# A rearranged beginning of a two-layer decoder trunk, with five repeated products on TensorE

**Profiler page.** The page is one execution under the profiler, slowest core; times in us unless marked ns, Lnnn a source line. Parts: engine busy times, 40 slices in busy tenths (PEclk is TensorE's granted clock), DMA queues, the critical chain, the costliest instruction groups (busy, mean ns, idle before and its releaser), DMA issues.

```text
span 1432.4 us, 21858 instructions
## 1 busy us (share of the span) xinstructions
PE 1382.6 (97%) x8152; PEld 1204.8 (84%) x8152; DVE 774.3 (54%) x1356; ACT 497.5 (35%) x766; POOL 165.7 (12%) x207
## 2 busy tenths in 40 slices
PE   2799999999999999999999999999999999999997
PEld 2688989888988888888899999998898888888887
DVE  7874757574586455664355545455566432344333
ACT  4423232313343212332236454545435321243220
POOL 8232424150000000000001101010000000000000
PEclk9899999999999999999999999999999999999998
DMA  9243433331265446562314221221123332323211
GB/s 378 96 176 120 144 118 119 118 104 60 74 230 182 175 176 229 184 217 81 109 60 145 63 89 61 94 68 53 53 89 103 90 101 88 102 89 94 97 59 59
DMA packets 47223, 169.95 MB, mean 119 GB/s; under 512 B 5024, under 2 KB 7200, under 8 KB 46384
## 3 DMA queue, kind: packets, MB, share of 16 engines
q1 hardware_dynamic: 46544, 164.73, 33.9%
q10 hardware_dynamic: 608, 4.23, 0.8%
HBM read 166.81 MB, written 2.13 MB: 118 GB/s over the span
## 4 chain that ended last, share of the span: by engine, by line
PE 90%; DVE 6%; ACT 2%; issue 1%; DMA 1%; POOL 0%; POOLq 0%; DVEq 0%; SPq 0%; ACTq 0%
PE bank L725 22%; PE bank L726 21%; PE bank L727 21%; PE bank L816 3%; PE bank L818 3%; PE bank L817 3%; PE bank L891 3%; PE bank L1101 2%; PE bank L1071 1%; PE bank L1087 1%; PE bank L910 1%; DVE modf L1294 1%; DVE wlo L1255 1%; DVE scr L1230 1%; PE bank L1124 1%
## 5 line engine op out<-in xcount | busy, mean ns | idle before, releaser
L350 ACT ACTIVATE whi<-raw 128x1024 fp32r<-128x1024 f32 x204 | 215.3, 1055 | 262.2 <-PE bank L727 252.2
L1255 DVE TENSOR_TENSOR wlo<-raw,whi 128x1024 fp32r<-128x1024 f32 x204 | 251.2, 1245 | 17.4 <-ACT whi L350 17.4
L668 POOL TENSOR_TENSOR rst<-ssq,mhalf 128x8 f32<-128x8 f32 (+2 forms) x29 | 42.3, 1469 | 1122.7 <-DVE ssq L1203 937.2
L1503 DVE TENSOR_TENSOR scr<-scr 128x512 f32<-128x512 f32 x64 | 44.3, 691 | 125.0 <-ACT scr L498 125.0
L725 PE MATMUL bank<-h1hi,whi 128*128 128x512 f32 (+1 forms) x288 | 107.3, 373 | 0.8 <-DVE h1lo L1235 0.7
L725 PE MATMUL bank<-h3hi,whi 128*128 128x512 f32 (+1 forms) x288 | 106.9, 371 | 0.8 <-DVE h3lo L1235 0.6
L726 PE MATMUL bank<-h1lo,whi 128*128 128x512 f32 (+1 forms) x288 | 107.3, 373 | 0.0
L725 PE MATMUL bank<-a1hi,whi 128*128 128x512 f32 (+1 forms) x288 | 106.6, 370 | 0.0
L726 PE MATMUL bank<-a1lo,whi 128*128 128x512 f32 (+1 forms) x288 | 106.5, 370 | 0.0
L727 PE MATMUL bank<-a1hi,wlo 128*128 128x512 f32 (+1 forms) x288 | 106.5, 370 | 0.0
L726 PE MATMUL bank<-h3lo,whi 128*128 128x512 f32 (+1 forms) x288 | 106.4, 369 | 0.0
(11 more groups left out here) (250 smaller groups left out, 3190.8 us busy)
## 6 DMA issues: line engine op xcount, KB each, us to landing
raw<-stream SPq DMA_DIRECT2D x208, 512.0 KB, 4.1
mring<-mod_rows SPq DMA_DIRECT2D x80, 512.0 KB, 3.5
modf<-mod_rows SPq DMA_DIRECT2D x8, 1024.0 KB, 18.1
fb<-negf ACTq DMA_DIRECT2D x4, 1024.0 KB, 6.0
x<-x_t SPq DMA_DIRECT2D x2, 1024.0 KB, 6.9
out_t<-x SPq DMA_DIRECT2D x8, 256.0 KB, 2.2
cb<-c_row SPq DMA_DIRECT2D x1, 512.0 KB, 4.0
wf<-w_forget SPq DMA_DIRECT2D x1, 512.0 KB, 4.3
```

The costliest lines, as they stand in the source:

```text
L350: S.activation(whi[:, j, :], raw[:, j, :], ACT.Copy).then_inc(w_hi, 1)
L668: G.tensor_tensor(rst[:, at:at + n], ssq[:, at:at + n], mhalf[:, 0:n], ALU.pow).then_inc(done, 1)
L1255: V.tensor_tensor(wlo[:, j, :], raw[:, j, :], whi[:, j, :].bitcast(F32), ALU.subtract).then_inc(w_lo, 1)
L1503: V.tensor_tensor(scr[j % 2][:, :], scr[j % 2][:, :], scr[j % 2][:, :], ALU.mult).then_inc(ff_sq, 1)
```

**Timings so far.**

| | us |
|---|---|
| time, median of 3 runs | 1434.14 (1430.69 to 1434.73) |
| the profiled execution: its time, its span | 1434.17, 1432.4 |
| TensorE busy over the span | 1382.6 (97%) |
| one group of sums for the mean (four tiles of 128 tokens) | 1.84 |
| GpSimd's root | 1.94 |
| the root's spread over the partitions, start and length | 20.68, 2.07 |
| first product of the first quad, start | 28.30 |
| pitch of that quad's products at first, and later | 0.43, 0.23 |
| splitting subtraction of VectorE (128 x 512), with GpSimd silent | 0.75 |

**Reference program.**

```python
def rmsnorm(x, w):
    return x * lax.rsqrt(jnp.mean(x * x, axis=-1, keepdims=True) + EPS) * w

c_act = jax.nn.silu(c)
mod = c_act @ w_mod[i] + b_mod[i]                      # 6 x 1024 per layer
sh1, sc1, g1, sh2, sc2, g2 = jnp.split(mod, 6, axis=-1)
h = rmsnorm(x, norm1_w[i]) * (1 + sc1) + sh1
proj = h @ w_in                                        # of the mixer
x = x + g1 * mixer(proj)
```

**Change tried.** x is loaded in four pieces and the rows of w_mod one by one, between the weights of the first quad. c comes as a column of the parameters; TensorE spreads silu(c) into PSUM, where VectorE reads it, and ScalarE copies it to SBUF for GpSimd. The squares of x are shared between ScalarE and VectorE, and TensorE adds up the four sums of pairs. The bias of the shift enters its dot product as a start value. VectorE makes only x times the root (a tile of its own, xn); ScalarE applies gain and shift and rounds the high part, and VectorE subtracts. One of the first four low parts of the weights goes from GpSimd to VectorE. Masks 4 to 7 are built after the scale products, in a tile of their own. On TensorE two float32 products of the identity with the first tile of x follow the sums and three follow the spread; their result in bank 4 is overwritten.

```diff
-            for j in range(4):
-                weight(0, j)
-            for k in range(2, KT):
-                first_rows(k)
+            for k in range(KT):
+                first_rows(KT + k)
+                if k < 2:
+                    weight(0, 2 * k)
                 first_rows(k)
+                if k < 2:
+                    weight(0, 2 * k + 1)
...
+            def upper_0(k):
+
                 act.wait_ge(h_t, k + 1)
-                S.activation(h0[0][:, k, :], scr[k % 2][:, :], ACT.Identity,
-                             bias=mod[:, SH1 + k:SH1 + k + 1]).then_inc(h_hi, 1)
...
+                S.activation(scr[k % 2][:, :], xn[:, k, :], ACT.Identity, scale=gain[:, k:k + 1],
+                             bias=mod[:, SH1 + k:SH1 + k + 1]).then_inc(h_32, 1)
+                act.wait_ge(h_32, k + 1)
+                S.activation(h0[0][:, k, :], scr[k % 2][:, :], ACT.Copy).then_inc(h_hi, 1)
...
             root(n_var, 1, TT, n_rst)
-            for j in range(4):
+            pool.wait_ge(w_lo, 1)
+            for j in range(1, 4):
                 lo(0, j)
-            pool.wait_ge(cact, 1)
-            for k in range(SHARED, KT):
-                pool.wait_ge(modf_in[k], 16)
+            pool.wait_ge(cb_in, 2)
+            for k in range(SCALES, KT):
+                pool.wait_ge(modf_in[KT + k], 16)
                 G.tensor_tensor(modf[:, KT + k, :], modf[:, KT + k, :], cb[:, :], ALU.mult).then_inc(scale_mul, 1)
+            for lv in range(4, MASKED):
+                mask(lv)
...
+            def warm(n):
+
+                for _ in range(n):
+                    PE.matmul(ps[4][:, :], ident[:, :], x[:, 0, :], start=True, stop=True)
...
             pe.wait_ge(consts, 1)
+            spread_c()
             norm_0()
+            warm(2)
+            spread_0()
+            warm(3)
...
+            for i in range(4):
+                dve.wait_ge(x_in[i], 16)
+                if i >= 2:
+                    dve.wait_ge(sq0_used, i - 1)
+                b = (sqb, acc)[i % 2][:, :]
+                link(V.tensor_tensor(b, x[:, 2 * i + 1, :], x[:, 2 * i + 1, :], ALU.mult))
+                dve.wait_ge(sq0, i + 1)
+                V.tensor_tensor(b, b, scr[i % 2][:, :], ALU.add).then_inc(add0, 1)
...
+            def row_dot(m):
+
+                dve.wait_ge(modf_in[m], 16)
+                return V.tensor_tensor_reduce(out=modf[:, m, :], in0=modf[:, m, :], in1=c_bank[:, :], scale=1.0,
+                                              scalar=par[:, C_BMOD + m:C_BMOD + m + 1] if m < KT else 0.0,
+                                              op0=ALU.mult, op1=ALU.add, accum_out=mod[:, m:m + 1])
...
             eps_var(NORM0_BANKS[0][:, 0:TT], TT).then_inc(n_var, 1)
-            first_dots(1)
+            lower(0, 0)
+            row_dot(SH1).then_inc(h_t, 1)
+            link(row_dot(SC1 + 1))
+            first_gain(1, mod[:, SC1 + 1:SC1 + 2])
             dve.wait_ge(n_bc, 1)
-            dve.wait_ge(masked, 1)
...
+            normed_0(0).then_inc(x_n, 1)
+            for k in range(1, KT):
+                normed_0(k).then_inc(x_n, 1)
+                if k == 1:
+                    lower_0(0)
+                row_dot(SH1 + k).then_inc(h_t, 1)
+                if k > 1:
+                    lower_0(k - 1)
+                if k + 1 < SCALES:
+                    link(row_dot(SC1 + k + 1))
+                    first_gain(k + 1, mod[:, SC1 + k + 1:SC1 + k + 2]).then_inc(s_g, 1)
+                elif k + 1 < KT:
+                    dve.wait_ge(scale_sum, k + 2 - SCALES)
+                    first_gain(k + 1, mod[:, SC1 + k + 1:SC1 + k + 2]).then_inc(s_g, 1)
+            lower_0(KT - 1)
```

More of the change, by code:

```diff
@@ L38 @@
 C_N1, C_N2, C_FIN, C_LB, C_GN, C_QN, C_KN, C_BF, C_BMOD = 0, 16, 32, 40, 64, 65, 66, 67, 68
-C_ALL = C_BMOD + 96
+C_C = C_BMOD + 96
+C_ALL = C_C + 8
 SH1, SC1, G1, SH2, SC2, G2 = (8 * i for i in range(6))
@@ L43, with build @@
 SPLITS = 10
-def build(nc, x_t, c_row, stream, mod_rows, w_forget, params, out_t):
+SCALES = 3
+def build(nc, x_t, stream, mod_rows, w_forget, params, out_t):
     keep = ExitStack()
@@ L64, in build @@
         dots = sb("dots", [P, 4], F32)
+        csil = sb("csil", [P, KT], F32)
         qkw = sb("qkw", [P, 1], F32)
@@ L82, in build @@
         lbc = sb("lbc", [P, 6 * KT], F32, layer0)
+        mtmp = sb("mtmp", [P, P], F32, layer0)
         hg = ExitStack()
@@ L87, in build @@
         modf = sb("modf", [P, 2 * KT, D], F32, head0)
+        xn = sb("xn", [P, KT, T], F32, head0)
         head0.close()
@@ L120, in build @@
         fscr = nc.dram_tensor("negf", [HEADS, T], F32).ap()
-        ps = [keep.enter_context(nc.psum_tensor(f"bank{i}", [P, T], F32)) for i in range(8)]
+        c_bank = keep.enter_context(nc.psum_tensor("bank01", [P, 2 * T], F32))
+        ps = [c_bank[:, T * i:T * i + T] for i in range(2)]
+        ps += [keep.enter_context(nc.psum_tensor(f"bank{i}", [P, T], F32)) for i in range(2, 8)]
         raw_in = [sem(f"raw_in{i}") for i in range(4)]
@@ L127, in build @@
         pe_blk = sem("pe_blk")
-        x_in = [sem(f"x_in{i}") for i in range(2)]
-        par_in, wf_in, c_in = (sem(n) for n in ("par_in", "wf_in", "c_in"))
-        modf_in = [sem(f"modf_in{i}") for i in range(KT)]
+        x_in = [sem(f"x_in{i}") for i in range(4)]
+        par_in, wf_in = sem("par_in"), sem("wf_in")
+        modf_in = [sem(f"modf_in{i}") for i in range(2 * KT)]
         mod_in = [sem(f"mod_in{i}") for i in range(2)]
@@ L135, in build @@
         masked = sem("masked")
-        cact = sem("cact")
+        cact, c_bc, cb_in = sem("cact"), sem("c_bc"), sem("cb_in")
+        sq0, add0, sq0_used = sem("sq0"), sem("add0"), sem("sq0_used")
         scale_mul, scale_sum = sem("scale_mul"), sem("scale_sum")
@@ L145, in build @@
         n_sum, n_var, n_rst, n_bc = (sem(n) for n in ("n_sum", "n_var", "n_rst", "n_bc"))
+        h_32, x_n, s_g = sem("h_32"), sem("x_n"), sem("s_g")
         h_t, h_hi, h_lo = (sem(n) for n in ("h_t", "h_hi", "h_lo"))
@@ L167, in build @@
         out_t_ready, out_done = sem("out_t_ready"), sem("out_done")
-        SHARED = 3
         TH = T // 2
@@ L176, in build @@
         UPD_AT = [0, 12, 20, 30, 42, 50]
-        SQ_AT = {1: 8, 2: 20, 3: 30, 4: 42}
-        ADD_AT = {1: 7, 2: 16, 3: 23, 4: 32}
+        SQ_AT = {1: 0, 2: 12, 3: 22, 4: 34}
+        ADD_AT = {1: 0, 2: 9, 3: 16, 4: 25}
         SUMS_BANK = {1: (0, 6), 2: (2, 3), 3: (0, 6), 4: (2, 3)}
@@ L283, in _, with first_rows @@
         def _(sp):
-            sp.dma_start(cb[:, :], c_row.partition_broadcast(P)).then_inc(c_in, 16)
             sp.dma_start(par[:, :], params).then_inc(par_in, 16)
[L286 to L292, removed]
+            for i in range(4):
+                sp.dma_start(x[:, 2 * i:2 * i + 2, :], x_t[:, 2 * i:2 * i + 2, :]).then_inc(x_in[i], 16)
+            def first_rows(m):
+                sp.dma_start(modf[:, m, :], mod_rows[m]).then_inc(modf_in[m], 16)
             def weight(quad, j):
@@ L302, in modulation @@
                              ).then_inc(mod_in[s], 16)
-            first_rows(0)
-            first_rows(1)
-            for j in range(4):
-                weight(0, j)
-            for k in range(2, KT):
+            for k in range(KT):
+                first_rows(KT + k)
+                if k < 2:
+                    weight(0, 2 * k)
                 first_rows(k)
+                if k < 2:
+                    weight(0, 2 * k + 1)
             for j in range(4):
@@ L370, in square_half @@
                 square(n, upd, 0, add, t, part(th), sqb)
-            act.wait_ge(c_in, 16)
-            S.activation(cb[:, :], cb[:, :], ACT.Silu).then_inc(cact, 1)
+            act.wait_ge(par_in, 16)
+            S.activation(csil[:, :], par[:, C_C:C_C + KT], ACT.Silu).then_inc(cact, 1)
             act.wait_ge(lb_mx, 1)
             S.activation(lbc[:, 24:48], lbc[:, 0:24], ACT.Exp).then_inc(lb_ex, 1)
[L376 to L381, removed]
@@ L382, in _, with first_hi @@
-            for j in range(4):
+            for i in range(4):
+                act.wait_ge(x_in[i], 16)
+                if i >= 2:
+                    act.wait_ge(add0, i - 1)
+                S.activation(scr[i % 2][:, :], x[:, 2 * i, :], ACT.Square).then_inc(sq0, 1)
+                if i in (1, 2):
+                    act.wait_ge(c_bc, 1)
+                    S.activation(cb[:, T * (i - 1):T * i], ps[i - 1][:, :], ACT.Copy).then_inc(cb_in, 1)
+            def first_hi(j):
                 act.wait_ge(raw_in[j], 16)
@@ L384, in _ @@
                 S.activation(whi[:, j, :], raw[:, j, :], ACT.Copy).then_inc(w_hi, 1)
-            for k in range(KT):
+            def upper_0(k):
                 act.wait_ge(h_t, k + 1)
-                S.activation(h0[0][:, k, :], scr[k % 2][:, :], ACT.Identity,
-                             bias=mod[:, SH1 + k:SH1 + k + 1]).then_inc(h_hi, 1)
-                if SHARED <= k + 1 < KT:
-                    m = KT + k + 1
-                    act.wait_ge(scale_mul, k + 2 - SHARED)
```

(127 more changed lines are left out.)

**Outcome.** Run time stayed within half a per cent, down by 0.34%.

The changed kernel takes 1428.98 us (median of 10 runs, 1428.65 to 1430.14), the kernel before 1433.97 us on the same chip: a ratio of 0.9966, with a 95% interval from 0.9957 to 0.9974. That is 5.0 us faster (3.7 to 6.2 by the interval) where 14.6 us were forecast. The profiled executions have spans of 1428.4 and 1432.4 us.

A forecast was written before the change was run, and what follows sets the result against it. The prediction took the first quad to be bound by VectorE's late normed eighths, not TensorE; ending it near 50 us instead of 65.0 should save about 15 us, giving 1419.5 us, range 1413.5 to 1427 us.

The forecast's parts named there:

- what bounds the beginning: First quad: TensorE needs about 22 us for 96 products but lasts from 28.30 to 65.0 us, awaiting normed eighths from VectorE.
- the contention with GpSimd: First quad: GpSimd stretches VectorE's row product from 1.22 to 3.39 us; afterwards 1.22, with the subtraction growing to some 2 us.
- seven more eighths at about 3.2 us: First quad: after the first eighth, seven more at about 3.2 us and 2.75 us of products end it near 50 us.
- The first eighth's products: Start of the first quad: squares end near 13.5 us, the spread near 20.5 us, the first eighth near 24 us.
- about 15 us should survive: After the first quad: what follows waits on its end, so about 15 us of gain should remain in the kernel's time.
- the five repeated products: TensorE before the first quad: fill its waits, delay spread or first product by at most about 1 us, give high clock.
- The way to no gain that the forecast named: First quad: GpSimd stretches VectorE to 5 us an eighth, quad ends near 64 us, 1433 us; within 0.3% 0.05, slower 0.02.

**Why the prediction was wrong.**

The main cause of the small gain, 5.0 us and not the 14.6 forecast, is two losses that the forecast did not have. In the first quad (the first four weight blocks, 96 products of TensorE that go through the eighths, 128 features each, of the normed input) VectorE and ScalarE waited for each other, which ended the quad 6.4 us late. And the change moved TensorE's operands in SBUF, which slowed the 512-column products of the mixer and the MLPs and cost some 5.4 us in all. Both were shown by runs of their own.

- **Right: the direction, and what bounds the beginning.** The forecast was a gain, because the first quad waits for the normed input, not for TensorE. It did, and what follows at once moved with its end: the quad ended 9.4 us earlier (56.37 against 65.72 us) and the mixer's first products came 9.5 us earlier.
- **Right: the contention with GpSimd.** It was to leave the row products, which read c from PSUM, and to stretch the subtraction to some 2 us. The row product with c in PSUM took 1.28 us beside GpSimd where the one with c in SBUF had taken 3.39, and the subtraction, with both inputs in SBUF, grew to 2.20 us. By "Who interferes with whom" in the Trainium skill's "SBUF — State Buffer", a VectorE instruction with two inputs in SBUF contends with a GpSimd instruction that reads SBUF, and one with a single such input, outside its two-port modes, does not. The trace agrees with both halves (2.20 against 0.69 us for the subtraction, 1.28 us for the row product).
- **Mis-sized: "seven more eighths at about 3.2 us".** Six of the seven came 4.65 to 5.05 us apart on VectorE; the last came 1.63 us behind the one before it, while TensorE was still busy with that one. The step added up VectorE's own work and left out the order on the two engines. ScalarE made the high part of eighth k first and only then summed the scale of eighth k + 1 (1.05 us); VectorE waited for that sum before gain, norming product and row product (0.27, 0.59 and 1.19 us); and ScalarE waited for the row product before the next high part (0.82 and 0.63 us). These add up to 4.55 us, and the hand-overs make 4.66. The quad so ended at 56.4 us, not near 50. By luck the miss was not larger: the first eighth's products were forecast for 24 us and began at 22.2. With the sum alone put one eighth ahead on ScalarE, VectorE took as little as 2.58 us an eighth once GpSimd's products were done, the quad ended at 49.99 us with TensorE as its limit from 32.86 us on, and the kernel took 1423.58 us. The first three eighths came no earlier by that; there the subtraction, 2.68 us beside GpSimd, still held VectorE.
- **Failed: "about 15 us should survive".** What follows the first quad was to keep what it gained; it was taken for granted, without a reason, that untouched code keeps its speed. New small tiles moved TensorE's large operands from 192 to 0 bytes past a multiple of 256 in layer 0 and from 0 to 64 in layer 1, and the pitch of 512-column products in the MLPs, start to start, rose from 228.9 to 232.4 ns and from 232.4 to 233.3 ns. Layer 1's attention, with products of 256 columns, became 2.2 us quicker by the same move (325.30 to 323.11 us), so the loss is a net one. With 448 unused bytes that restore the offsets the changed kernel took 1423.64 us, 5.3 us less; the kernel before, with nothing but the new offsets, took 1.0038 times its time, 5.4 us more (3.3 to 7.5 by the interval).
- **Failed in its use, harmless in cost: the five repeated products.** They were expected to cost at most 1 us and to bring a high clock to the first products. They did bring it there (starts 0.23 us apart, and 0.43 us without them), but 15 of the quad's 96 products started 0.43 us apart with them as without: the clock fell later instead. And TensorE waits for the round of VectorE and ScalarE anyway. Without them the kernel took 1428.68 us, within the spread of the 1428.98 us with them.

The sum with the measured terms: 14.6 us forecast, less 6.4 us for the late end of the quad (56.4 against 50), less about 5.4 us for the moved operands, plus 0.7 us because the quad before ended at 65.7 and not at the 65.0 that the prediction read, leaves 3.5 us against 5.0 measured (3.7 to 6.2 by the interval). The difference is within what the intervals of those terms allow. The way to no gain that the forecast named had 5 us an eighth, near the 4.66 measured, but for another reason: GpSimd's contention, which here fell into VectorE's idle time (0.46 us of that were left where the subtraction took 2.20).

**What to carry to other kernels.**

Price a stage shared by engines by following one item through the order of both queues, not by each engine's own work: here moving one sum ahead, with no work saved, was worth as much (5.4 us) as the whole change (5.0). The same kernel with both repairs, this order and the old offsets, was not run. When a kernel is bound by TensorE, note where its streamed operands lie before and after any change of the allocation, and compare the pitch of untouched products first; a few unused bytes can be worth as much as a rewritten stage. Before TensorE's idle time is filled to raise its clock, look whether TensorE is the next limit, and count afterwards how many products ran at the low clock: here as many as without.

**What the runs showed of the hardware that was not expected.**

The pitch of TensorE's float32 products of 512 columns at the high clock depends on where the moving operand starts in SBUF:

| bytes past a multiple of 256 | mean pitch, ns | seen in |
|---|---|---|
| 192 | 228.9 | layer 0 of the kernel before, and of the changed one with 448 unused bytes |
| 0 | 232.4 | layer 1 of both of these, layer 0 of the changed kernel, a0 moved alone |
| 64 | 233.3 | layer 1 of the changed kernel and of the kernel before with its offsets |

The order is another for products of 256 columns. With the operand y of the output projections as the moving one, the mean pitch over 189 distances is 116.0 ns at 192 bytes, 120.4 (layer 0) and 120.1 ns (layer 1) at 0, and 114.9 ns at 64, so the offset that is slowest for 512 columns is the quickest of the three for 256. The stationary operand's place may count too: the attention's 256-column products that stream the weights past its input went from 122.8 ns in the kernel before to 121.4 ns in the changed one, though of the two operands only the input had moved; no run moved that tile alone.

512 columns at 2.4 GHz are 213.3 ns, so 15.6 to 20.0 ns come on top. By "Wait — 56ns, not 53.3ns?" in the Trainium skill's "TensorE: Matmul & The Clock Gate", warm products of 512 columns start 215.7 ns apart; here, each behind a weight load of its own, they start 228.9 ns apart at best, and the measurement decides. Why the offset matters, whether the address itself or the distance from the weight tiles counts, whether the pattern repeats at 256 bytes or at more, and what other offsets give stays open.
